# Shift and scale products of an encoder step: four strips of 256 columns, eight pieces of two contraction tiles

## The edit

The piece sizes become eight times 2. A modulation step now takes one whole ring slot: two contraction rows by shift and scale, four products at once in the four column strips, each 256 columns wide (before: one contraction row, shift and scale, each in two halves of 64 columns per tile of the piece). The two contraction rows are now left in different rows of the result and are added by the small matmul that turns rows into columns: its right side is no longer the identity's columns but `pick`, which has ones for both rows. That small matmul runs once for each tile instead of once for two, and the copy ahead of it is twice as wide for each tile.

```diff
-PIECE_KT = [2, 2, 4, 4, 2, 2]
+PIECE_KT = [2] * 8
...
+    pick = sb("pick_rows", [P, 2, 2], where=s1)
...
+        ident4 = ident[:, :].rearrange("p (i c) -> p i c", c=32)[:, :, 0:2]
+        dve.tensor_tensor(pick[:, :, :], ident4[:, 0:2, :], ident4[:, 2:4, :], ALU.add)
...
-            dve.tensor_copy(modrow[:, 0:64 * nk], bank(6 + p % 2)[:, 0:64 * nk]).then_inc(mod_row.sem, 1)
+            dve.tensor_copy(modrow[:, 0:P * nk], bank(6 + p % 2)[:, 0:P * nk]).then_inc(mod_row.sem, 1)
...
-            if k == 0 and p > 1:
+            if k % per < per - 1:
+                return
+            if i == 0 and p > 1:
                 pe.wait_ge(mod_row.sem, mod_row.at(p - 1))
                 pe.wait_ge(mod_ready.sem, mod_ready.at(p - 1))
             pe.wait_ge(ada_loaded[n % ADA].sem, ada_loaded[n % ADA].at(ada_landed(n)))
 
-            for t in range(4):
-                ins = pe.matmul(bank(6 + p % 2)[32 * t:32 * t + 2, 0:64 * nk], cTv[:, k, :],
-                                ada_slot(p, i)[:, k % per, t // 2, 64 * nk * (t % 2):64 * nk * (t % 2 + 1)],
-                                start=(k == 0), stop=(k == KT - 1), tile_position=(0, 32 * t))
-            if k % per == per - 1:
-                ins.then_inc(ada_used.sem, 1)
+            for t in range(2 * per):
+                ins = pe.matmul(bank(6 + p % 2)[32 * t:32 * t + 2, 0:P * nk], cTv[:, per * i + t // 2, :], ada_slot(p, i)[:, t // 2, t % 2, :],
+                                start=(i == 0), stop=(i == ADA_SLOTS[p] - 1), tile_position=(0, 32 * t))
+            ins.then_inc(ada_used.sem, 1)
 
         def columns(p):
 
             pe.wait_ge(mod_row.sem, mod_row.at(p + 1))
-            for h in range(PIECE_KT[p] // 2):
-                ins = pe.matmul(bank(6 + p % 2)[:, 256 + 8 * h:264 + 8 * h].rearrange("p (i w) -> p i w", w=2), modrow[:, P * h:P * h + P],
-                                ident[:, :].rearrange("p (i c) -> p i c", c=32)[:, :, 0:2], start=True, stop=True)
+            for h in range(PIECE_KT[p]):
+                ins = pe.matmul(bank(6 + p % 2)[:, 256 + 4 * h:260 + 4 * h], modrow[:, P * h:P * h + P],
+                                pick[:, :, :].rearrange("p s w -> p (s w)"), start=True, stop=True)
```

More of the change, by code:

```diff
@@ L1235, in mod_columns @@
                 dve.wait_ge(hf_ready.sem, hf_ready.at(3 * KT0[p - 1]))
-            columns_ = bank(6 + p % 2)[:, 256:256 + 4 * nk].rearrange("p (h i w) -> p w i h", i=4, w=2)
+            columns_ = bank(6 + p % 2)[:, 256:256 + 4 * nk].rearrange("p (h i w) -> p i w h", i=2, w=2)
             for sc in range(2):
                 for w in range(2):
-                    ins = dve.tensor_tensor(m[:, 4 * sc:4 * sc + nk, w].rearrange("p (i h) -> p i h", i=2), columns_[:, w, 2 * sc:2 * sc + 2, :],
-                                            b_col[:, KT * sc + KT0[p]:KT * sc + KT0[p + 1]].rearrange("p (i h) -> p i h", i=2), ALU.add)
+                    ins = dve.tensor_tensor(m[:, 4 * sc:4 * sc + nk, w], columns_[:, sc, w, :],
+                                            b_col[:, KT * sc + KT0[p]:KT * sc + KT0[p + 1]], ALU.add)
             ins.then_inc(dve_chain.sem, 1)
```

## What the kernel has to compute

```python
def _mixer_inputs(x, c, w_in, w_ada, b_ada):
    mod = jnp.einsum('bd,dn->bn', jax.nn.silu(c), w_ada) + b_ada   # w_ada: 2048 x 6144
    shift, scale, gate = jnp.split(mod, 3, axis=-1)
    h = x * (1 + scale[:, None, :]) + shift[:, None, :]
    z = jnp.einsum('btd,dn->btn', h, w_in)                         # w_in: 2048 x 5192
    ...
```

## The kernel as it stood

| | us |
|---|---|
| median of the timed runs | 1969.61 |
| the profiled execution | 1966.82 |
| its span | 1964.8 |
| TensorE busy in the span | 1866.6 (95%) |
| VectorE busy | 978.6 (50%) |
| ScalarE busy | 625.2 (32%) |
| GpSimd busy | 681.7 (35%) |

### Its profile

The page is one execution under the profiler, slowest core; times in us unless marked ns, Lnnn a source line. Parts: engine busy times, 40 slices in busy tenths (PEclk is TensorE's granted clock), DMA queues, the critical chain, the costliest instruction groups (busy, mean ns, idle before and its releaser), DMA issues.

```text
span 1964.8 us, 36463 instructions
## 1 busy us (share of the span) xinstructions
PE 1866.6 (95%) x13351; PEld 1557.7 (79%) x13351; DVE 978.6 (50%) x2525; ACT 625.2 (32%) x1360; POOL 681.7 (35%) x860
## 2 busy tenths in 40 slices
PE   6789999999999999999999998989999899999996
PEld 3467787669999999999999997656665688888775
DVE  2334413467777788874000002987777433334646
ACT  1122233421111111111111114987887511212220
POOL 1122211012222222222222223876666643344671
PEclk8899999979999999999999999999999999999998
DMA  8774433112222222222222235532111144346664
GB/s 265 254 237 146 128 83 114 32 46 89 80 87 85 87 87 87 87 87 87 87 86 87 83 107 120 125 90 58 42 47 42 56 125 121 119 117 168 195 184 117
DMA packets 209732, 213.27 MB, mean 109 GB/s; under 512 B 23168, under 2 KB 167296, under 8 KB 208784
## 3 DMA queue, kind: packets, MB, share of 16 engines
q1 hardware_dynamic: 177808, 172.21, 31.6%
q10 hardware_dynamic: 30480, 35.25, 5.2%
q0 software_dynamic: 1328, 4.26, 0.7%
HBM read 181.31 MB, written 34.55 MB: 110 GB/s over the span
## 4 chain that ended last, share of the span: by engine, by line
issue 43%; PE 26%; POOL 17%; ACT 5%; DVE 4%; DMA 4%; SPq 1%; POOLq 1%; ACTq 0%; DVEq 0%
POOL w_lo L1138 8%; POOL w_lo L1170 7%; PE psum L1775 4%; PE psum L1732 3%; PE psum L1754 3%; DMA ada_ring<-in_w_ada_dram 2%; PE psum L1598 2%; ACT p_rows L998 2%; PE psum L1556 2%; PE psum L1600 2%; PE psum L1599 2%; PE psum L1641 2%; PE psum L1643 1%; PE psum L1642 1%; ACT over_z_evacuated L1020 1%
## 5 line engine op out<-in xcount | busy, mean ns | idle before, releaser
L1641 PE MATMUL psum<-h_hi,w_hi 128*128 128x364 f32 (+1 forms) x1728 | 577.4, 334 | 6.8 <-POOL w_lo L1138 6.2
L1643 PE MATMUL psum<-h_lo,w_hi 128*128 128x364 f32 (+1 forms) x1728 | 567.4, 328 | 0.0
L1642 PE MATMUL psum<-h_hi,w_lo 128*128 128x364 f32 (+1 forms) x1728 | 565.6, 327 | 0.0
L1138 POOL TENSOR_TENSOR w_lo<-w_raw,w_hi 128x512 fp32r<-128x512 f32 x144 | 185.4, 1288 | 701.7 <-ACT w_hi L857 701.6
L1641 PEld LDWEIGHTS psum<-h_hi,w_hi 128*128 128x128 f32 x1728 | 325.7, 188 | 44.6 <-issue 36.8
L1642 PEld LDWEIGHTS psum<-h_hi,w_lo 128*128 128x128 f32 x1728 | 325.7, 188 | 0.0
L1643 PEld LDWEIGHTS psum<-h_lo,w_hi 128*128 128x128 f32 x1728 | 325.3, 188 | 0.0
L857 ACT ACTIVATE w_hi<-w_raw 128x512 fp32r<-128x512 f32 x144 | 90.7, 630 | 477.7 <-PE psum L1643 453.1
L1317 DVE MAX8 top<-scores 128x8 f32<-128x384 f32 (+6 forms) x210 | 185.4, 883 | 80.2 <-DVE scores L1320 80.0
L1170 POOL TENSOR_TENSOR w_lo<-w_raw,w_hi 128x512 fp32r<-128x512 f32 x112 | 161.8, 1446 | 180.0 <-ACT w_hi L1034 180.0
L1829 PE MATMUL psum<-w_hi,mixed_halves 128*128 128x512 f32 x448 | 176.0, 393 | 8.6 <-POOL w_lo L1170 8.6
(11 more groups left out here) (222 smaller groups left out, 2813.5 us busy)
## 6 DMA issues: line engine op xcount, KB each, us to landing
w_raw<-in_w_in_dram SPq DMA_DIRECT2D x144, 256.0 KB, 2.8
w_raw<-in_w_out_dram SPq DMA_DIRECT2D x256, 128.0 KB, 3.0
z_transposed<-z_evacuated ACTq DMA_DIRECT2D x32, 544.0 KB, 2.7
ada_ring<-in_w_ada_dram SPq DMA_DIRECT2D x64, 256.0 KB, 3.9
ada_ring<-in_w_ada_dram SPq DMA_DIRECT2D x32, 512.0 KB, 5.2
stage<-in_w_ada_dram SPq DMA_DIRECT2D x32, 512.0 KB, 3.9
over_z_evacuated<-z_transposed SPq DMA_DIRECT2D x32, 272.0 KB, 4.4
q_transposed<-z_transposed SPq DMA_DIRECT2D x16, 272.0 KB, 4.8
```

The lines of the kernel that those rows point to most:

```text
L1138: pool.tensor_tensor(v(wlo), raw3[ch][:, :, 0:width], v(whi).bitcast(F32), ALU.subtract).then_inc(lo_ready.sem, 1)
L1641: pe.matmul(Z, w(whi), hh[:, kt_, a:b], start=(kt_ == 0), stop=False)
L1642: pe.matmul(Z, w(wlo), hh[:, kt_, a:b], start=False, stop=False)
L1643: ins = pe.matmul(Z, w(whi), hl[:, kt_, a:b], start=False, stop=(kt_ == KT - 1))
```

## Forecast, written ahead of the run

It took TensorE's waits for uneven w_ada transfers to bound the opening: 20 us less from equal pieces, about 5 from modulation matmuls, some 4 back in small costs, so 1969.6 - 21 = about 1948.5 us, range 1939 to 1960 us.

## Timing with the edit

Faster: a run takes 1.3% less time than it did.

The changed kernel took 1943.97 us (median of 4 runs, 1937.97 to 1949.38), the kernel before 1972.53 us over the same runs; the ratio is 0.9868, with a 95% interval of 0.9836 to 0.9900, about 26 us less (20 to 32 us by the interval). Timed once more with the experiments it took 1950.84 us against 1973.57 us, ratio 0.9884 (0.9860 to 0.9909), some 23 us less.

What follows compares the result with a forecast made beforehand.

Steps and rivals of the forecast that it cites:

- What bound it: Opening stage, 40 to 120 us: TensorE idles 15.0 us; matmuls on slots of pieces of four wait 13.5 us for transfers.
- The sum for equal pieces: Opening stage: 35.0 us, seven pieces at 24.2 us and a last of 14.6 us make 219 us, 20 us less.
- The modulation matmuls: Opening stage: 64 groups of 256 columns take 42.2 us against 47.6 us, about 5 us less.
- Small costs: Opening stage: eight more small column matmuls with waits and two more boundaries cost some 4 us; VectorE's 30 additions have room.
- The way it could have been slower: Opening transfers in 1 KB rows reach only some 200 GB/s: stage ends near 248 us, kernel near 1979 us; slower, chance 0.04.
- The gain reaches the end: After the opening stage: TensorE holds what follows, so the whole 21 us comes off the kernel's 1969.6 us.

## Afterwards

### Why the prediction came out right, and where its steps were wrong

Main cause: the opening stage became 21.4 us shorter (its last sum came at 217.0 us in place of 238.3 us) because two things came together. Pieces of equal size spread the demand for w_ada, and the modulation steps of a ring slot stand together at the place where the second stood. TensorE's idle time in the stage fell from 18.7 to 3.8 us and its busy time from 184.6 to 178.2 us. Of the busy time 3.9 us are the clock: that much less the unchanged instructions took when half the bytes of the bursts were left out and the granted clock was 1.00 in place of 0.97. Equal pieces alone gave 6.2 us (232.1 us), the new steps alone 3.9 us (234.5 us), and equal pieces with the old 128-column matmuls merely put in pairs gave all of it (217.0 us). Given the new steps, equal pieces were worth 17.5 us; given equal pieces, the pairs were worth 15.1 us. These shares are read from one profile of each kernel; the medians of the timed runs separate equal pieces alone from both parts by 5 us only (1955.88 and 1950.84 us), at mean clocks of 0.992 to 0.993 and 0.984 to 0.990.

The prediction was 1948.5 us, 21 us less; measured were 1943.97 us and a ratio of 0.9868, some 26 us less (some 23 us less when timed again). Point by point:

- **What bound it: right.** It named the bursts of w_ada that the two pieces of four contraction tiles ask for. With half the bytes of those bursts left out, and the same matmuls, the stage was 11.7 us shorter: 7.7 us of idle time and 3.9 us of busy time. The sum had no term for the clock. TensorE's idle time between 40 and 120 us fell from 15.0 to 1.9 us.
- **The sum for equal pieces: failed.** It took seven pieces at the length of the kernel's first piece, 24.2 us, and credited the 20 us to equal pieces. The 24.2 us was a misreading of the chain of work that ended last. Its row of 59.19 us is the transfer that ends the next wait: 59.19 us is where that transfer begins, not where piece 0 ends, and its 8.5 us are the transfer's length, not a wait of TensorE, which waited 2.7 and 2.1 us in that time. The timeline of the kernel before shows the first product of piece 1 (the 72-row block, 128*72) at 60.79 us:

```profile
59.06 0.43 PE L1598 MATMUL psum<-h_hi,w_hi 128*128 128x360 f32 x1
...
60.25 0.61 PE L1556 MATMUL psum<-ada_ring,c_transposed 128*2 128x256 f32 x8
60.79 0.39 PE L1598 MATMUL psum<-h_hi,w_hi 128*72 128x364 f32 x1
```

  From 35.04 us that is 25.7 us, and the sum becomes 35.0 + 180.3 + 14.6 = 229.9 us: 8.4 us less than before, close to the 6.2 us that equal pieces alone gave. In the timeline of equal pieces alone the first products of pieces 1 to 6 stand 26.1 to 27.4 us apart (from 58.93 to 191.91 us), in that of the changed kernel 23.5 to 25.0 us (from 58.49 to 178.53 us). So 24.2 us is about what a piece takes with both parts, and not with equal pieces alone.
- **The modulation matmuls: mis-sized, and for the wrong reason.** The prediction subtracted busy time, 47.6 - 42.2 = 5 us, as the worth of 256 columns. Their width is worth nothing that these runs show. The place of the steps is worth 15.1 us, in two ways. First, turns: a single step between two units costs 0.53 us (1.52 us for a unit with it, 0.99 us without) and a pair 0.71 us (1.70 us). The first of a pair thus carries some 0.35 us that the second does not, and equal pieces in the old order have 14 turns a piece where the new order has 8. By these prices 12 x 0.53 + 2 x 0.71 = 7.8 us become 8 x 0.71 = 5.7 us, 2.1 us in each of seven pieces, 14.7 us. That is too much: TensorE's busy time in the stage fell from 188.0 us with equal pieces alone to 178.2 us with both parts, by 9.8 us. The price holds for a step between two units; that of the steps behind transposes of x was not read. Second, slack: a slot is given back after its second step, but was needed at its first. Made to wait at the old place, with nothing else moved, the changed kernel ended its stage at 226.4 us, 9.4 us later. The same run splits the 15.1 us in one order: with fewer turns, but the slot still awaited at the old place, the stage ended 5.7 us earlier than with equal pieces alone (226.4 against 232.1 us), and the later need of the slot gave the other 9.4 us. Taken in the other order the shares can differ: no kernel had the turns of the old order with the slack of the new, which its data do not allow.
- **Why equal pieces alone gave so little.** They take out waits, but add turns: two pieces of four had 2 x 14 turns, the four pieces of two in their place have 4 x 14. By the prices above the four cost 4 x 7.8 = 31 us; the two, with steps of 256 columns, 2 x (12 x 0.71 + 2 x 1.07) = 21 us, if a second step costs 0.35 us less than a first, some 10 us less. Measured it was less than that: at a clock of 1.00 TensorE was busy 188.0 us in the stage with equal pieces alone and 180.7 us with the old pieces (half the bytes of the bursts left out), 7.3 us. So 9.6 us of idle time and 3.9 us of low clock were saved and 7.3 us of work added, which makes the 6.2 us.
- **Small costs: right in kind.** The small matmuls are busy 4.5 us in place of 2.4 us, as 32 records in place of 16, of the 4 us that were put down for them and two more piece boundaries; the boundaries were not measured by themselves. VectorE had room, busy 21.7 and 22.8 us in 40.
- **The way it could have been slower** (transfers in rows of 1 KB reach only 200 GB/s): it did not come; 236 and 265 GB/s were moved. Its price was not fully worked out: 35 us, 188 us of transfers and the last piece's 14.6 us make 237.6 us, and for the other 10 us up to the 248 us it named nothing.
- **The gain reaches the end: right.** What follows took 1726.5 us in the profile of the kernel before and 1730.7 and 1728.1 us in the two of the changed one; over all eight profiles it was 1722.9 to 1732.1 us, shortest where the mean clock was highest (0.992).

So the total was near by luck, because two errors cancelled: a piece read as 1.5 us too short, seven times, some 11 us, stood in for a gain by placement that was 15.1 us and was taken for 5 us.

A rule of the Trainium skill bears on the price of a turn. The page "TensorEngine Tiling (Array Packing)", section Tiling Modes, says that changing the tiling mode, not just the tile, drains TensorE. The modulation products use four strips of 32 columns and the products of h the whole array, so each turn changes the mode twice; the 0.35 us by which a first step is dearer than a second is what this trace shows of it. That the drain is this cost was not tested by itself.

### What to carry to other kernels

Where small matmuls in column strips are put between large ones, price a turn (the change from one kind of matmul to the other and back) and not the columns alone: read the distance from one turn to the next in the timeline against the same stretch without a turn, and put together whatever waits for the same buffer. In a ring, take a buffer at the place where it can be given back; the wait put one unit earlier cost 9.4 us here. Measure a start in the timeline of the engine, not by a transfer's row in the chain. And split a change before crediting its parts: here each part alone gave 6.2 and 3.9 us, and together 21.4 us.

### What was not expected of the hardware

- Four strips at 128 columns twice and at 256 columns once take the same: 0.62 and 0.61 us from the first start to the last end, 1.69 and 1.70 us from turn to turn.
- A lone turn to the strips of eight records of 128 columns costs 0.53 us and the next eight records only 0.18 us more.
- The waits came with a price beyond their own length. The same instructions of the opening stage kept TensorE busy 184.6 us at a granted clock of 0.97, in the kernel before, and 180.7 us at 1.00, with half the bytes of the bursts left out. In the kernel before the row of 65 to 70 us reads 0.50, the level of 1.2 GHz, and TensorE had just waited 2.7 us for the ring. The page "TensorE: Matmul & The Clock Gate", section "HAM oscillation — how this bites in real kernels", of the Trainium skill tells of waits for transfers that lower the clock; the row of 40 to 80 us agrees, with 0.91 where TensorE idled 7.4 us and 1.00 in the changed kernel, where it idled 1.7 us.
- The clock rows of the first 30 us can mislead. From 20 to 30 us they read 0.50 in the kernel before and 1.00 in the seven other profiles, but the modulation products of one slot (eight matmuls of 128 columns or four of 256) took 1.03 or 1.04 us there in all eight, and 0.61 or 0.62 us later on. By the durations the clock was low in all of them, and the 1.00 is not the clock of that stretch. The first product of the chain came at 35.04 us in the kernel before and at 34.95 us in the changed one.
